# A prefetch hint for the jump back, at the top of the loops over pairs of experts on four engines

## The chip, the cores and the metric

One core of a Trainium2 chip runs one program. The metric is the device time of an execution in microseconds (us); less is better. The core has five engines, each with an instruction stream of its own: TensorE (PE; its weight loads stand under PEld), VectorE (DVE), ScalarE (ACT), GpSimd (POOL) and SyncE (SP). In front of each engine stands a sequencer, which reads the stream in order, does the branches, register operations and waits itself, and hands the rest to the engine. Rows marked "q" behind the engine's name (PEldq, DVEq) are the sequencer's own instructions.

## The reference

One layer of an encoder on 256 tokens of width 1024: an attention part (a 2-D neighbourhood branch and a latent branch, merged by gates) and a mixture of 32 experts, of which each token uses 4. The change lies in the experts:

```python
logits = xf @ w_router + b_router
top_vals, top_idx = lax.top_k(logits, 4)
gates = softmax(top_vals)
...
hcat = xblk @ w1[e] + b1[e]
y = clamped_swiglu(hcat) @ w2[e] + b2[e]
out = sum over the 4 experts of a token of gate * y
```

All is float32. The weights of an expert are w1, 1024x2048, and w2, 1024x1024; each is read once.

## The kernel before, in words

The attention part, the router and the tables (how many tokens each expert has, and which) are straight code up to about 450 us. Then comes the sweep over the experts. It is written as steps `step(e, b)`, where e is the expert and b is its place in a pair (0 or 1). Each engine has its own `step`. Four of them, PE, ACT, DVE and POOL, run their steps through `over_experts_i` (L512): steps 0 and 1 are written out, a loop with i = 1 to 14 runs steps 2i and 2i+1 (L517), and steps 30 and 31 are written out. SP, which issues the transfers of the weights, has a loop of the same shape in `over_experts` (L493), which the change doesn't touch. The loops of the five engines know of each other through semaphores only.

The weights come in units of 1 MB, eight of w1 and four of w2 for an expert, into a ring of 12 slots. SP issues a unit when PE has counted the slot's last unit as done (`unit_done`).

A step of PE (L1653) does this, in order:

- It loads the token counts that it branches on from SBUF into registers (`flag`, L1526, a `value_load` at L1530): the count of expert e, that of expert e + 1, and at b = 0 those of the pairs before and after (four loads), at b = 1 that of its own pair (three loads).
- It waits for `lin_raw` and `glu_made` of the expert, then for `bias_made`, and starts the next expert's sums with the bias (`bias`, products at L1564).
- It runs the eight w1 units of the next expert (L1578), with the combination of the last pair (L1636, L1640) or the transposes of the shares (L1620) between the second and the third unit, at b = 0 also the gathering of the next pair's tokens (L1550).
- It runs the four w2 units of this expert (L1592).
- It waits for `u_made` and transposes the next expert's hidden values (`turn_hidden`, L1607). This is the last work of a step, and in the second step of a pair the last work ahead of the jump back.

Where an expert has more than 64 tokens, a second half of the products is run under `If(count > half_cap)` (L1538); so passes of the loop differ in length with the data.

DVE's step begins with a copy of the expert's result out of PSUM (L1232), ACT's with the other half of it (L918); both wait for the end of the w2 units. POOL's begins with a wait for the first w1 unit of the step and a column for the bias (L731).

```python
count = flag(cnt_i, e)
following = None if last(e) else flag(cnt_i, e + 1)
before = flag(pair_i, e - 1) if b == 0 and not first_step(e) else None
coming = flag(pair_i, e + 2) if b == 0 and not (isinstance(e, int) and e + 2 >= NE) else None
own = flag(pair_i, e) if b == 1 else None
```

Of the kernel before, what the change touches and what calls it, by code (L numbers as in the profile page):

```python
# [43 lines left out]
NE, TOPK = 32, 4  # L44
# [152 lines left out]
def build(nc, x, c, w_ada, b_ada, g_attn_pre, g_attn_post, w_in, b_gate, na_rpb, q_norm_g, kv_norm_g,  # L197
# [21 lines left out]
    with ExitStack() as ctx:  # L219
# [292 lines left out]
        def over_experts_i(eng, step, pair_of):  # L512

            step(0, 0)

            step(1, 1)
            with eng.Fori(1, NE // 2 - 1) as i:  # L517
                pair_of["i"] = i
                step(2 * i, 0)
                step(2 * i + 1, 1)  # L520
            pair_of["i"] = None
            step(NE - 2, 0)
            step(NE - 1, 1)
# [69 lines left out]
        def _(pool):  # L593
# [90 lines left out]
            def sweep(r):  # L684
# [59 lines left out]
                def step(e, b):  # L744
# [7 lines left out]
                    if b == 1 and not last(e):  # L752
                        weights(e + 1, n, first_scalar + 2 * n + 2)

                over_experts_i(pool, step, pair_of)

            pair_of = {"i": None}
# [4 lines left out]
        def _(act):  # L762
# [142 lines left out]
            def sweep(r):  # L905
# [37 lines left out]
                def step(e, b):  # L943
# [9 lines left out]
                    if b == 0 and not (isinstance(e, int) and e + 2 >= NE):  # L953
                        tokens(e // 2 + 1 if isinstance(e, int) else pair_of["i"] + 1)

                over_experts_i(act, step, pair_of)
                result(NE, 0)

# [9 lines left out]
        def _(dve):  # L968
# [257 lines left out]
            def sweep(r):  # L1226
# [33 lines left out]
                def step(e, b):  # L1260
# [4 lines left out]
                    if not last(e):  # L1265
                        activation(e + 1)

                over_experts_i(dve, step, pair_of)
                result(NE, 0)
                add_pair(PAIRS - 1)  # L1270
# [489 lines left out]
```

## Time and profile before

| | |
|---|---|
| median of 3 runs | 1513.8 us |
| lowest, highest | 1513.77, 1515.16 us |
| the profiled execution, its own time | 1514.95 us |
| its span, first to last instruction | 1513.2 us |
| PE busy | 1354.3 us (90%) |
| DVE, ACT, POOL busy | 445.3, 305.8, 188.8 us |
| granted TensorE clock, mean | 0.92 |
| data moved | 469.89 MB, mean 311 GB/s |

[...] The loops begin at about 474 us on PE and end at about 1451 us. In the chain of work that ended last, "issue" is time in which the engine waited for nothing that the profile shows.

### The profile page before, as it was taken

How to read it: one execution, taken by the hardware profiler on the slowest of the kernel's cores; microseconds unless marked ns; L12 is line 12 of the kernel's file. 1: busy time of each engine (PE TensorE's matmuls, PEld its weight loads, DVE VectorE, ACT ScalarE, POOL GpSimd, SP SyncE). 2: the span in 40 equal slices, each digit the busy share in tenths (PEclk: the TensorE clock that was granted, in tenths of full speed). 3: DMA queues.
4: the chain of work that ended last, by engine and by line, in shares of the span. 5: the costliest groups of instructions: out<-in, count | busy, mean ns of one | idle time of the engine just before them, and what ended most of it. 6: DMA issues, size and time to landing. Idle time of an engine off the chain costs nothing.

```text
span 1513.2 us, 17290 instructions
## 1 busy us (share of the span) xinstructions
PE 1354.3 (90%) x6162; PEld 625.0 (41%) x6163; DVE 445.3 (29%) x485; ACT 305.8 (20%) x406; POOL 188.8 (12%) x290
## 2 busy tenths in 40 slices
PE   0499977885789999999999999999999999999995
PEld 0386656674333434343434343333333333343431
DVE  2653677656022112212121212222221222011223
ACT  1143232433111111111111111211211112011112
POOL 4022233201201010110101010101101101010000
PEclk9599787896789999999999999999999999999998
DMA  9745455546489888998888899999999999767892
GB/s 272 281 143 182 153 196 192 202 146 264 156 332 421 347 328 324 369 366 333 320 359 320 308 350 373 423 415 422 422 418 422 422 418 389 300 254 284 316 399 78
DMA packets 77141, 469.89 MB, mean 311 GB/s; under 512 B 7920, under 2 KB 8064, under 8 KB 27408
## 3 DMA queue, kind: packets, MB, share of 16 engines
q1 hardware_dynamic: 74432, 460.10, 78.5%
q0 software_dynamic: 2672, 9.28, 1.9%
q8 instruction: 25, 0.41, 0.1%
q14 instruction: 12, 0.10, 0.0%
HBM read 466.73 MB, written 2.62 MB: 310 GB/s over the span
## 4 chain that ended last, share of the span: by engine, by line
PE 86%; DVE 5%; ACT 3%; DMA 3%; issue 3%; SPq 0%; DVEq 0%; ACTq 0%
PE bank L1578 36%; PE bank L1592 17%; PE bank L1334 9%; PE bank L1550 5%; PE bank L1564 5%; PE bank L1636 5%; DMA t_ring<-in_w_ada 3%; PE bank L1607 1%; PE bank L1454 1%; DVE a_acc L989 1%; ACT t_ring_lo L418 1%; PE bank L1430 1%; PE bank L1620 1%; DVE t_nmx L1100 1%; PE bank L1389 1%
## 5 line engine op out<-in xcount | busy, mean ns | idle before, releaser
L1578 PE MATMUL bank<-a_more_ring,a_tok 128*64 128x512 f32 x1152 | 289.1, 651 | 0.0
L1578 PE MATMUL bank<-t_ring,a_tok 128*64 128x512 f32 x1216 | 268.4, 596 | 0.0
L1592 PE MATMUL bank<-t_ring,a_uT 128*64 128x512 f32 x1152 | 253.2, 593 | 0.7
L1249 DVE TENSOR_SCALAR a_glu<-bank 128x512 f32<-128x512 f32 x64 | 41.8, 689 | 489.6 <-PE bank L1578 489.6
L1578 PEld LDWEIGHTS bank<-a_more_ring,a_tok 128*64 128x64 f32 x1152 | 83.7, 149 | 186.4 <-issue 186.2
L1578 PEld LDWEIGHTS bank<-t_ring,a_tok 128*64 128x64 f32 x1216 | 87.6, 138 | 176.4 <-issue 176.4
L934 ACT ACTIVATE a_lin<-bank 128x512 f32<-128x512 f32 x64 | 38.2, 597 | 599.1 <-PE bank L1578 593.6
L1592 PEld LDWEIGHTS bank<-t_ring,a_uT 128*64 128x64 f32 x1152 | 82.1, 137 | 157.5 <-issue 156.7
L1564 PE MATMUL bank<-a_b1sb,a_bsel 32*64 32x512 f32 x296 | 81.8, 680 | 25.5 <-issue 23.4
L1237 DVE TENSOR_TENSOR a_out_acc<-bank,a_out_acc 128x1024 f32<-128x1024 f32 x32 | 37.7, 1220 | 218.6 <-PE bank L1640 218.6
L1334 PE MATMUL bank<-t_ring_lo,a_hT 128*128 128x512 f32 (+1 forms) x288 | 93.7, 405 | 3.5 <-DVE a_mT_lo L1038 1.8
L1232 DVE COPY a_ys<-bank 64x1024 f32<-64x1024 f32 x32 | 39.3, 1228 | 179.4 <-PE bank L1592 179.4
L1636 PE MATMUL bank<-a_ys,a_wT 128*128 128x512 f32 x168 | 76.3, 602 | 1.4 <-ACT a_ys L918 1.4
L696 POOL COPY a_scW<-t_ptab 128x8 f32 (+1 forms) x16 | 3.0, 190 | 597.2 <-PE bank L1620 597.2
L918 ACT ACTIVATE a_ys<-bank 64x1024 f32<-64x1024 f32 x32 | 32.6, 1017 | 202.9 <-PE bank L1592 202.9
L989 DVE SCALAR_TENSOR_TENSOR a_acc<-t_ring,t_st,a_acc 128x1024 f32<-128x1024 f32 x48 | 65.7, 1369 | 24.4 <-DMA t_ring<-in_w_ada 23.4
L1550 PE MATMUL bank<-a_sel,a_xs_hi 128*128 128x128 f32 x336 | 67.6, 284 | 1.8 <-issue 1.8
L1550 PE MATMUL bank<-a_sel,a_xs_lo 128*128 128x128 f32 x336 | 66.9, 282 | 0.0
L1334 PEld LDWEIGHTS bank<-t_ring_lo,a_hT 128*128 128x128 f32 x288 | 57.9, 205 | 15.8 <-DVE a_mT_lo L1038 2.1
L1300 PE MATMUL bank<-a_acc,t_con 128*128 128x512 f32 x24 | 15.1, 761 | 50.9 <-DVE a_acc L989 50.9
L1550 PEld LDWEIGHTS bank<-a_sel,a_xs_hi 128*128 128x128 f32 x336 | 52.8, 198 | 15.6 <-issue 15.6
L418 ACT ACTIVATE t_ring_lo<-t_ring 128x2048 fp32r<-128x2048 f32 (+2 forms) x25 | 46.8, 1879 | 52.8 <-PE bank L1334 38.6
(212 smaller groups left out, 1256.1 us busy)
## 6 DMA issues: line engine op xcount, KB each, us to landing
t_ring<-in_w SPq DMA_DIRECT2D x256, 1024.0 KB, 9.2
a_more_ring<-in_w SPq DMA_DIRECT2D x128, 1024.0 KB, 7.3
t_ring<-in_w_ada SPq DMA_DIRECT2D x24, 1024.0 KB, 5.2
t_ring<-in_w_in SPq DMA_DIRECT2D x14, 1024.0 KB, 5.3
t_ring<-in_w_out SPq DMA_DIRECT2D x4, 1024.0 KB, 4.8
a_gates<-in_b_gate POOLq DMA_DIRECT2D x2, 1024.0 KB, 26.4
t_ring<-in_w_na_up SPq DMA_DIRECT2D x2, 1024.0 KB, 4.9
t_ring<-in_w_mla_up SPq DMA_DIRECT2D x2, 1024.0 KB, 4.8
```

Of the source, the lines that this page charges most:

```text
L418: act.activation(hi_of(*name)[:, 0:n], unit_at(*name)[:, 0:n], ACT.Copy).then_inc(front_hi, 1)
L934: act.activation(lin[:, g].rearrange("p (j k q) -> p j k q", j=2, k=2), pairs[:, 1, g], ACT.Copy).then_inc(lin_raw, 1)
L989: ins = dve.scalar_tensor_tensor(acc[:, i % 2], src[:, q], st[:, 16 + k:17 + k], acc[:, i % 2], ALU.mult, ALU.add)
L1232: dve.tensor_copy(ys[HALF:P, :, b], psum[HALF:P, 4 * BANK:6 * BANK].rearrange("p (g n) -> p g n", g=2)).then_inc(ys_dve, 1)
L1237: ins = dve.tensor_tensor(out_acc[:, tt], psum[:, (4 + 2 * tt) * BANK:(6 + 2 * tt) * BANK], out_acc[:, tt], ALU.add)
L1249: dve.tensor_scalar(glu[:, g].rearrange("p (j k q) -> p j k q", j=2, k=2), pairs[:, 0, g], LIMIT, None, ALU.min).then_inc(glu_made, 1)
L1334: last_product = pe.matmul(b, lhs, rhs, start=(whole[0] and which == 0 and i == 0 and part == 0), stop=(whole[1] and which == 1 and i == c ...
L1550: ins = pe.matmul(target[:, cc * P:(cc + 1) * P], src[:, tt, k], sel[:, tt, g].rearrange("p x s -> p (x s)"), start=(i == 0 and tt == 0), ...
L1564: pe.matmul(ps[2 * g + c // 2][h * HALF:(h + 1) * HALF], bsel[:, x], b1sb[:, c * BANK:(c + 1) * BANK], start=True, stop=False, skip_group_ ...
L1578: ins = pe.matmul(ps[2 * g + c // 2][h * HALF:(h + 1) * HALF], tok[:, g, k, x], w[:, c * BANK:(c + 1) * BANK], start=False, stop=(k == KD ...
L1592: ins = pe.matmul(ps[4 + g][rows * HALF:(rows + 1) * HALF], uT[:, g, 2 * (blk // 2) + k, blk % 2], w[:, k, part * BANK:(part + 1) * BANK], ...
L1636: pe.matmul(ps[4 + 2 * tt + part][:], wT[:, g, part, tt], ys[:, g, part], start=(g == 0), stop=True, skip_group_check=True)
```

## The change

```diff
             step(1, 1)
-            with eng.Fori(1, NE // 2 - 1) as i:
+            with nc.Fori(1, NE // 2 - 1, engines=[eng.engine], hint_back_edge=True) as i:
                 pair_of["i"] = i
                 step(2 * i, 0)
                 step(2 * i + 1, 1)
```

## Rows read from the trace of the kernel before

**Rows 1.** The page's part 4: the chain that ended last, by engine.

```profile
PE 86%; DVE 5%; ACT 3%; DMA 3%; issue 3%; SPq 0%; DVEq 0%; ACTq 0%
```

**Rows 2.** The chain in order of time, 900 to 1300 us: start, length, what.

```profile
918.02 0.59 PE bank L1607 x4
918.61 1.89 issue
920.50 1.93 PE bank L1564 x8
922.43 5.25 PE bank L1578 x16
...
956.42 0.59 PE bank L1607 x4
957.01 1.86 PE bank L1564 x8
958.87 3.58 PE bank L1578 x16
...
980.36 0.59 PE bank L1607 x4
980.95 1.88 issue
982.83 2.78 PE bank L1564 x8
985.61 6.08 PE bank L1578 x16
```

**Rows 3.** Waits of PE, 470 to 1450 us: total us, times, longest.

```profile
PE bank L1564 <- issue: 21.4, 13, 1.9
```

**Rows 4.** Line 517, the loop, whole span: ns min/median/max, first and last start.

```profile
L517 PEldq FUSED_REGOPS  x14: 59/59/59, 473.6 to 1383.4; - x14
...
L517 POOLq COMPARE_BRANCH  x14: 40/45/57, 532.4 to 1439.2; - x14
...
L517 ACTq COMPARE_BRANCH  x14: 40/45/45, 550.4 to 1446.9; - x14
...
L517 DVEq COMPARE_BRANCH  x14: 50/56/63, 552.8 to 1449.3; - x14
...
L517 PEldq COMPARE_BRANCH  x14: 76/208/214, 554.3 to 1450.9; - x14
```

**Rows 5.** Line 1530, the register loads, 619 to 625 us, columns as before.

```profile
L1530 PEldq FUSED_REGOPS  x7: 51/146/151, 621.2 to 623.5; - x7
L1530 PEldq SEQ_ASSERT  x4: 18/18/18, 621.4 to 623.7; - x4
L1530 PEldq TENSOR_LOAD <-t_cnt_i x2: 295/300/306, 620.8 to 621.6; - x2
L1530 PEldq TENSOR_LOAD <-t_pair_i x2: 298/302/306, 622.3 to 623.1; - x2
```

**Rows 6.** DMA queues, 475 to 555 us: packets, MB, share of 16 engines.

```profile
q1 hardware_dynamic: 3840, 27.99, 89.6%
q8 instruction: 5, 0.08, 0.4%
```

**Rows 7.** All DMA queues that moved anything, 551 to 1440 us.

```profile
q1 hardware_dynamic: 44218, 322.04, 91.7%
```

**Rows 8.** Three stretches: us, PE busy (x), PEclk, DMA share, GB/s.

```profile
957.00:962.40 5.40, 5.40 (x26) 1.00 1.02 426
920.50:927.60 7.10, 7.10 (x24) 0.76 1.01 422
982.80:991.60 8.80, 8.77 (x24) 0.61 1.00 418
```

**Rows 9.** Waits of the other engines, 617 to 631 us: total us, times, longest.

```profile
POOL a_bsel L731 <- PE bank L1578: 18.6, 1, 18.6
ACT a_ys L918 <- PE bank L1592: 4.5, 1, 4.5
...
DVE a_ys L1232 <- PE bank L1592: 1.9, 1, 1.9
```

## The prediction

> **What bounds the kernel now.** I read the chain of work that ended last first. PE holds 86% of it, and 3% is "issue" [rows 1]. The loops over pairs, from 474 to 1451 us, are nearly all PE in that chain, so a change at their top counts by what it does to PE; the other three engines count if they make PE late.
>
> Next I read the same chain in order of time where a pass ends and the next begins [rows 2]. The first pair of joints is regular: PE's last work of a pass is the four transposes of L1607; then stand 1.89 us of "issue" (918.61 us), and then the bias of L1564. Two steps on, at 980.95 us, there are 1.88 us again. Between the two steps of one pass, at 957.01 us, the bias follows the transposes at once. So PE stands still at the jump back and not at the joint that has none. Over all passes the waits of PE show 13 such gaps with 21.4 us together [rows 3]. The loop has 14 passes [rows 4], so one pass begins without a gap.
>
> That a gap stands at the jump invites the reading that the jump is what costs. The sequencer's rows say what fills it. The closing branch itself takes 208 ns when taken and 76 ns at the last pass, when it isn't [rows 4]. Behind it come the register loads of the step: in the gap around 622 us the first starts at 620.8 and the fourth at 623.1 us [rows 5], (623.1 - 620.8) / 3 = 0.77 us from one to the next, so about 4 x 0.77 = 3.1 us for the four. A step with b = 1 has three. PE drains what the sequencer had handed it before the jump while the first two or so are loaded, and the rest is the gap. It is a gap of loads, with one branch in it.
>
> [...] In the first pass, 475 to 555 us, the instruction queue q8 moved 5 packets [rows 6]; from 551 to 1440 us, which holds the taken jumps but the first few hundred ns of the first, no instruction queue moved anything: the one queue listed is q1, that of the weights [rows 7]. [...]
>
> **The change part by part.** [...] A bound from the other side: if the hint made a taken branch as cheap as one not taken, PE would gain 208 - 76 = 132 ns [rows 4] in each of 13 jumps, 1.7 us. I take 0, as the row is of a branch's own work, and there is no transfer behind it.
>
> [...]
>
> What it adds on PE: one sequencer instruction at the top of each pass, between the closing branch and the loads. No row shows this instruction. The nearest is the register operation that now stands first in the loop, at 59 ns [rows 4]. The records don't fill the time: per load the rows add up to 302 + 146 + 18 + 51 = 517 ns [rows 5], against 770 ns from load to load, so (770 - 517) / 4 = 63 ns lie between one record and the next. I take 59 + 63 = 0.12 us. The lower bound is 0 (it runs beside something); the upper one is that of the dearest sequencer instruction here without a load, the taken branch, 208 + 63 = 0.27 us.
>
> It counts in the passes that begin with a gap, as there PE waits for the sequencer and for nothing else: 13 of 14 [rows 3]. 13 x 0.12 = 1.6 us slower, with bounds 0 and 13 x 0.27 = 3.5 us. In the fourteenth the sequencer is ahead of PE, which hides it; without that cover it is 0.12 us more.
>
> What it adds on the other three: the same instruction once per pass. Their closing branches take 45 to 56 ns [rows 4]. ACT then stands idle for 4.5 us and DVE for 1.9 us before they copy the result, both waiting for PE's L1592, and POOL for 18.6 us, waiting for L1578 [rows 9]. 0.12 us lies in each of those waits, so I cost it at nothing. Without that cover it would be 0.12 us for ACT's or DVE's copy of a result, which PE's combination reads only at 985.61 + 6.08 = 991.7 us, 11 us after the w2 units ended [rows 2].
>
> What changes with a longer gap: behind each gap PE's clock falls. Where there is no gap, the bias and the 16 products behind it take 1.86 + 3.58 = 5.44 us, at a granted clock of 1.00, its upper level of 2.4 GHz [rows 2, 8]. Behind the gap of 918.61 us they take 1.93 + 5.25 = 7.18 us at a mean of 0.76, and behind that of 980.95 us 2.78 + 6.08 = 8.86 us at 0.61 [rows 2, 8]: a part of each stretch ran at the lower level, 1.2 GHz. A gap thus costs 1.7 us more in its cheap form and 3.4 us in its dear one, for the same 1.9 us of idling. In the six regular passes from 918 to 1230 us the forms alternate, three and three. Gaps of 2.0 instead of 1.9 us needn't change the mix, but can: one that turns is 1.7 us either way. I take no net change.
>
> The sum: 0 + 1.6 + 0 + 0 = +1.6 us. The profiled execution took 1514.95 us (its span of 1513.2 and 1.75 around it) and would take 1516.5; it was 1.15 above the median, so against the median of 1513.8 the forecast is 1515.4 us. About 0.2%, 3.0 us, is what a measurement of this kernel can tell from no change; this is half of it.
>
> **The rivals.**
>
> 1. *The hint fetches (slower).* If the hint orders the target's block even when it is at hand, every pass brings a transfer on the instruction queue, and PE waits if the new block takes the place of one that it needs next. A packet took 80 x 16 x 0.4% / 5 = 1.0 us [rows 6]. 13 to 14 stalls of 1.0 us and the 1.6 us above give 1529 to 1530; with the dear form of the clock's fall behind half of them, 6 x 1.7 = 10 us more, 1540. For it: nothing shows what the hint does with a target that is there. Against: the 5 packets of a pass stayed for 889 us [rows 6, 7], so there is room for them, and nothing is gained by reading one again. It decides from the first jump on: q8 has packets between 551 and 1440 us or not. Chance 0.10.
> 2. *The clock's falls get dearer (slower).* If the longer gaps turn two or more cheap falls into dear ones, 2 to 6 x 1.7 = 3.4 to 10 us come on top of 1.6: 1519 to 1525. For it: the two forms stand behind gaps of equal length [rows 2, 8], so what decides between them is something that a shift of 0.12 us per pass can move. Against: it can move either way, and the three runs lie within 1.4 us. Chance 0.12.
> 3. *The falls get cheaper (faster).* The same the other way: 3 to 6 x 1.7 = 5 to 10 us less, with the 1.6: 1505 to 1510. Chance 0.06.
> 4. *The jump pays a fetch now (faster).* If each of 13 jumps waited for a packet of 1.0 us [rows 6] that the hint brings early, it is 13 us less and 1.6 more: 1502. [...] Rows 7 speak against it; a fetch that leaves no packet would have to hide in the branch's 208 ns [rows 4], which can't hold 1.0 us. Chance 0.03.
> 5. *The hint does nothing*, or costs no time: 1513.8. Chance 0.07, within the bound of no change.
>
> **How the numbers follow.** The forecast has 0.62. Slower by over 0.2% (above 1516.8) are rivals 1 and 2, 0.22, and a little of the forecast's own upper bound (3.5 us lies just past 3.0), 0.02: 0.24. Faster by over 0.2% are rivals 3 and 4, 0.09. The rest, 0.67, is no change. The range: the bounds of the hint's cost alone give 1513.8 - 1.7 to 1513.8 + 3.5, 1512.1 to 1517.3. To hold 8 in 10 it has to take in most of rival 2, up to four falls turned (1.6 + 6.8): 1522; and one fall turned the other way on the lower side, 1512.1 - 1.6: 1510.5. Left out are rivals 1 and 4, the far part of 2 and most of 3, together just under 2 in 10.
>
> **What would show it.** In the changed kernel's profile a prefetch hint stands on L517 14 times on each of PE's, ACT's, DVE's and POOL's sequencers; on PE its record is 20 to 200 ns. The gaps ahead of L1564 in the waits of PE are still 13 and hold 21.4 + 1.6 = 23 us; the regular one is 2.0 instead of 1.88 us. The branch of L517 stays at about 208 ns, and the instruction queues stay empty from 551 to 1440 us. The waits of ACT, DVE and POOL on PE stay as they are. Wrong would make it: packets on q8 during the loop (rival 1), gaps shorter than 1.88 us (a fetch, or work of the branch, that I didn't see), or bias and first products whose mix of 7.2 and 8.9 us has moved (rivals 2, 3).

## The result and the profile after

The changed kernel takes 1517.1 us (median of 17 runs, 1513.5 to 1519.9), the one before 1513.8 us (17 runs beside them, 1507.3 to 1515.6). The ratio is 1.0029 with a 95% interval of 1.0018 to 1.004: slower by 2.7 to 6.1 us. A second set of runs, told below, gives 1.0021 (1.0012 to 1.003). The forecast was 1515.4 us, in the range of 1510.5 to 1522.

The hint stands where it was expected. This is line 517 of the changed kernel over the whole span, in the columns of [rows 4]:

```profile
L517 POOLq BRANCH_PREFETCH_HINT  x14: 31/31/60, 458.0 to 1355.7; - x14
...
L517 ACTq BRANCH_PREFETCH_HINT  x14: 31/31/55, 465.7 to 1373.6; - x14
...
L517 DVEq BRANCH_PREFETCH_HINT  x14: 39/39/61, 468.1 to 1376.1; - x14
...
L517 PEldq BRANCH_PREFETCH_HINT  x14: 36/36/52, 470.0 to 1383.4; - x14
...
L517 PEldq COMPARE_BRANCH  x14: 85/226/226, 550.9 to 1451.1; - x14
```

The page counts 17346 instructions, as against 17290 before: 56 more, 14 on each of the four engines. At the jump of 978 us the hint starts at 978.38 us, between the closing branch (978.05 us) and the register operation that stood first in the pass before (978.47 us). It is 36 ns long on PE, and the branch that closes the loop has grown from 208 to 226 ns [rows 4]. The branches of L1538 have a median of 209 ns over the span, as against 202; both have grown in every run below with the hint on PE and in none without it.

The waits of PE from 470 to 1450 us, in the columns of [rows 3], and the chain in order of time at the three joints that [rows 2] show (two at a jump, the middle one within a pass):

```profile
PE bank L1564 <- issue: 23.4, 13, 2.1
```

```profile
915.21 0.59 PE bank L1607 x4
915.79 2.06 issue
917.85 2.94 PE bank L1564 x8
920.79 5.92 PE bank L1578 x16
...
955.46 0.59 PE bank L1607 x4
956.05 1.86 PE bank L1564 x8
957.91 3.58 PE bank L1578 x16
...
979.40 0.59 PE bank L1607 x4
979.99 2.04 issue
982.03 2.27 PE bank L1564 x8
984.30 4.89 PE bank L1578 x16
```

The gap at the jump is 2.04 to 2.06 us, 0.16 more than before; the joint within a pass has none, as before. The first jump here has the dear form of the clock's fall behind it (2.94 + 5.92 = 8.86 us) and the second the cheap one (7.16 us), the other way round than before. Their granted clocks are the same two as in [rows 8] (us, PE busy, PEclk, DMA share, GB/s):

```profile
917.80:926.70 8.90, 8.85 (x25) 0.62 1.02 424
982.00:989.10 7.10, 7.07 (x24) 0.76 1.02 423
```

From 551 to 1440 us only the queue of the weights moved anything, as in [rows 7]:

```profile
q1 hardware_dynamic: 44004, 320.43, 91.3%
```

The spans of the two profiled executions mislead here: 1513.2 and 1513.4 us. The changed one came to the bias behind its first jump at 554.9 us, the other at 558.1 us, and that part of the program has no hint in it but in the first pass; over the profiles below this moment lies anywhere from 550 to 560 us. So the stage has to be compared: from the start of the bias behind the first jump back to that of the bias behind the thirteenth, PE took 828.8 us before and 832.2 us after. Those are 3.4 us more, of which the gaps hold 1.7 us. This is the row of their waits in that stretch, before and then after:

```profile
PE bank L1564 <- issue: 18.2, 11, 1.9
```

```profile
PE bank L1564 <- issue: 19.9, 11, 2.1
```

The other 1.7 us is PE's work being slower, with the same 3744 products in either stretch: what the clock's falls cost. The trace's record of the granted clock is in shares of full speed, 1.00 or 0.50 and no other, and not in GHz. It has 61.4 us of this stretch at 0.50, the lower level, before and 3.4 us more after, and 3.4 us at half the speed lose 1.7 us. But they don't stand behind a gap: added up, the falls behind the jumps are as long as before. The new one begins at 812.8 us, behind a joint within a pass that has no gap. These are its products, before and then after (columns of [rows 8]):

```profile
815.20:822.10 6.90, 6.90 (x32) 1.00 0.72 283
```

```profile
812.20:820.90 8.70, 8.70 (x34) 0.80 0.66 260
```

The experiments ask whose hint costs this, whether it is the hint or any delay, and whether the second half belongs to the first.

### The profile page after: what moved, and what is told of

It is laid out like the page before. It is cut to its first block, busy times and chain, and to the rows that moved or that the text cites. A ratio compares the mean times of both kernels' runs of the same rounds, so it can differ in the third digit from the quotient of the medians.

```text
span 1513.4 us, 17346 instructions
## 1 busy us (share of the span) xinstructions
PE 1352.1 (89%) x6162; PEld 622.6 (41%) x6163; DVE 445.2 (29%) x485; ACT 305.9 (20%) x406; POOL 188.6 (12%) x290
## 4 chain that ended last, share of the span: by engine, by line
PE 86%; DVE 5%; issue 3%; ACT 3%; DMA 3%; SPq 0%; DVEq 0%; ACTq 0%
PE bank L1578 36%; PE bank L1592 17%; PE bank L1334 9%; PE bank L1564 5%; PE bank L1550 5%; PE bank L1636 5%; DMA t_ring<-in_w_ada 3%; PE bank L1607 1%; DVE a_acc L989 1%; PE bank L1454 1%; PE bank L1620 1%; PE bank L1430 1%; ACT t_ring_lo L418 1%; DVE t_nmx L1100 1%; PE bank L1389 1%
```

## The experiments

Theory A is that the hint is one more instruction in PE's sequencer, at a place where PE waits for the sequencer. Its rivals are that another engine's hint makes PE late (B), that the hint costs by what it does to fetching and branches (C), and that the jump itself holds PE back, not the loads behind it (D).

**The hint on PE alone, and on the other three alone.**

```diff
+            hinted = eng.engine == mybir.EngineType.PE      # second run: !=
-            with eng.Fori(1, NE // 2 - 1) as i:
+            with nc.Fori(1, NE // 2 - 1, engines=[eng.engine], hint_back_edge=hinted) as i:
```

Expected of PE alone:

> The hint on PE alone; ACT, DVE and POOL have the loop of before. Theory A (the hint is a delay in PE's sequencer, ahead of PE's gap): the time of the whole change, before plus 2 to 6 us; 13 gaps ahead of L1564 with 23.4 us together, the regular one 2.04 to 2.06 us. Rival B (the hints of the other three engines make PE late): before plus at most 1 us, gaps as before, 21.4 us.

Expected of the other three:

> The hint on ACT, DVE and POOL alone; PE has the loop of before. Theory A: the time of before within 0.1%, the regular gap 1.88 us and the 13 gaps 21.4 us together. Rival B: before plus 3 to 6 us.

PE alone gives 1.0041 (1.0028 to 1.0054) of before, the other three 0.9999 (0.999 to 1.0007). The chain of the run with the hint on the three, at the same joints (start, length, what; L1565 is the bias here), shows the gap of before:

```profile
913.47 1.88 issue
915.35 2.13 PE bank L1565 x8
917.48 5.03 PE bank L1579 x16
...
975.77 1.88 issue
977.65 2.99 PE bank L1565 x8
```

and that of the run with the hint on PE the gap of after:

```profile
914.61 2.06 issue
916.67 2.81 PE bank L1565 x8
919.48 6.05 PE bank L1579 x16
...
978.80 2.04 issue
980.84 2.14 PE bank L1565 x8
```

All of the cost is PE's. B has fallen: 42 hints on three engines are not measurable.

**A delay that is no hint.**

```diff
+            spare = eng.alloc_register(f"spare{nc.next_id()}") if ... else None     # on PE alone
             with eng.Fori(1, NE // 2 - 1) as i:
                 pair_of["i"] = i
+                if spare is not None:
+                    for k in range(1):
+                        eng.reg_mov(spare, k)
```

> No hint; PE's loop begins with one move of a constant to a spare register, an instruction of the sequencer of about the hint's length (38 ns where the profile shows one). Theory A (any delay does the same): the regular gap 1.98 us or so, 13 gaps with about 22.7 us, the time 1 to 5 us above before. Rival C (what the hint does to the fetching of instructions or to the branches costs the time, not its slot): the time of before within 0.1%, though the gap is longer.

The gap is 1.97 us and the time 1.0034 (1.002 to 1.0048) of before. A move of a constant to a register that nothing reads costs what the hint costs, within the intervals, though its gaps are 0.08 us shorter than the hint's. So nothing that the hint may do to fetching is needed to explain the time. A small part of C stays: the branches, which the move leaves at 208 and 202 ns, are longer with the hint, and that goes some way to the 0.08 us.

**The loads taken away from the joint.** At the top of a step only the count that the bias branches on is loaded; the other loads are issued after two w1 units.

```diff
-                    count = flag(cnt_i, e)
                     following = None if last(e) else flag(cnt_i, e + 1)
-                    before = ...; coming = ...; own = ...
+                    def later():
+                        return flag(cnt_i, e), ..., ..., ...
...
                         for j in range(8):
+                            if j == COMBINE_AT:
+                                count, before, coming, own = later()
```

> No hint; of PE's four register loads at the top of a step only the count that the bias branches on stays there, the others are loaded ahead of the third w1 unit, with 24 products handed to PE before them. Theory A (the gap is made of loads in the sequencer): no gap ahead of L1564 in the loop, 21.4 us less, and with no fall of the clock behind the joint 1.7 to 3.4 us less in each of 12 to 13 passes: 1513.8 - 21 - 20 to 44 = 1449 to 1473 us. Rival D (the jump itself holds PE back): a gap of over 0.5 us stays at each jump and the time falls by less than 20 us.

It takes 1468.4 us, 0.9706 (0.9692 to 0.9719) of before. No gap is left at any jump. The chain of this run, at two jumps (the groups that begin at 954.95 and 1010.23 us) and at the joint within a pass between them:

```profile
954.95 0.59 PE bank L1607 x4
955.53 1.86 PE bank L1564 x8
957.40 3.58 PE bank L1578 x16
...
986.29 0.59 PE bank L1607 x4
986.87 1.86 PE bank L1564 x8
988.74 3.58 PE bank L1578 x16
...
1010.23 0.59 PE bank L1607 x4
1010.81 1.86 PE bank L1564 x8
1012.68 3.58 PE bank L1578 x16
```

The jump is still there and PE doesn't see it: with one load left, the sequencer ran the branch of L517 at 1008.9 us, 1.9 us before PE began the bias. A gap doesn't need a jump either. The first of the 13 gaps of before stands at the loop's entry, which PE reaches from straight code, and it is as long as those behind a jump; with the hint it has grown like them (before, then after):

```profile
475.30 1.88 issue
```

```profile
471.68 2.04 issue
```

So D has fallen, though the jump has its share in the sequencer's chain: from the start of its branch to that of the first load are about 0.4 us (979.0 to 979.4 us before). Behind the jumps the bias and the first products now run at a granted clock of 1.00 (5.44 us, or 7.06 us where a second half runs). Two falls are left in the loop, at 797 and 1295 us, 6.8 us at 0.50 in all, and no gap of the bias stands ahead of them. It isn't all gain: with PE faster, other waits come up that weren't there before. These are the waits of PE from 420 to 1460 us (total us, times, longest):

```profile
PE bank L1592 <- DMA t_ring<-in_w: 3.3, 6, 0.6
PE bank L1620 <- ACT a_uT L922: 1.7, 1, 1.7
PE bank L1636 <- ACT a_ys L918: 1.4, 1, 1.4
PE bank L1578 <- DMA t_ring<-in_w: 0.8, 2, 0.5
```

**The hint where there is no gap.** The late loads and the hint on all four engines together.

> The late loads of the fourth run, and the hint on all four engines. Theory A (the hint costs only where PE waits for its sequencer): the fourth run's 1468.4 us within 0.15%, no gap ahead of L1564 in the loop. Rival C (the hint costs in itself): 2 to 6 us more than the fourth run.

1468.4 us, 0.9686 (0.9666 to 0.9705) of before: the median of the run without the hint to 0.1 us, and no gap ahead of the bias in the loop. Where PE doesn't wait for its sequencer, 14 hints on PE show no cost. Five executions tell this to about 3 us only, which is no less than what the whole change costs; that there is no gap which a hint could lengthen is the stronger evidence.

**More and less of the gap.** One load more at the top of a step with b = 0, and one load less there (the one for the gathering moved to where it is used); no hint in either.

```diff
+                    fifth = flag(cnt_i, e) if b == 0 else None
```

```diff
-                    coming = flag(pair_i, e + 2) if b == 0 and ... else None
...
                     if b == 0 and not (isinstance(e, int) and e + 2 >= NE):
+                        coming = flag(pair_i, e + 2)
```

> No hint; a fifth register load, used by nothing, at the top of each step with b = 0. Theory A with gaps alone: the regular gap 1.88 + 0.76 = 2.64 us, 13 x 0.76 = 10 us more than before, and up to 10 us from dearer falls of the clock if they follow the gap's length: 1523 to 1533. If the falls don't follow the gap's length: 1521 to 1525.

> No hint; one of the four register loads (the count that the gathering branches on) is moved to where it is used, so three stay at the top of a step with b = 0. Theory A with gaps alone: the regular gap 1.88 - 0.76 = 1.12 us, 10 us less than before: 1503. If shorter gaps also make cheap falls of the clock out of dear ones, or none, up to 30 us less still: 1475 to 1503.

Five loads take 1542.9 us, 1.0183 (1.017 to 1.0197) of before, 10 us past the upper end of what was expected; 4 us of the surplus lie behind the thirteenth jump (130.2 instead of 126.2 us from its bias to the end: 0.6 us of gap at step 30, where the fifth load stands too, and the rest in falls of the clock). Three loads take 1493.2 us, 0.9856 (0.9841 to 0.9871). The gaps are 2.52 and 1.19 us:

```profile
929.01 2.52 issue
931.53 3.05 PE bank L1564 x8
934.58 5.81 PE bank L1578 x16
```

```profile
972.85 1.20 issue
974.05 1.93 PE bank L1564 x8
975.98 5.28 PE bank L1578 x16
```

**The whole change once more**, beside the last three.

> The whole change once more, on this chip, beside the others. Theory A: 2 to 6 us above before, 13 gaps with 23.4 us together, falls of the clock of both forms behind them.

1517.3 us, 1.0021 (1.0012 to 1.003), 13 gaps with 23.4 us.

All profiles in one table. "Loop" is from the start of the bias behind the first jump back to that of the bias behind the thirteenth, "gaps" the idle time before the bias within it by the waits of PE, "rest" their difference, "lower level" the time in the loop at 0.50 by the trace's record of the granted clock; times in us.

| run | median | loop | gaps | rest | lower level |
|---|---|---|---|---|---|
| three loads | 1493.2 | 815.0 | 11.1 | 803.9 | 47.8 |
| before | 1513.8 | 828.8 | 18.2 | 810.6 | 61.4 |
| hint on the other three | 1512.7 | 828.7 | 18.2 | 810.5 | 61.4 |
| a move on PE | 1517.7 | 833.0 | 19.1 | 813.9 | 68.3 |
| hint on PE | 1519.1 | 832.2 | 19.9 | 812.3 | 64.9 |
| the change | 1517.1 | 832.2 | 19.9 | 812.3 | 64.9 |
| the change again | 1517.3 | 832.2 | 19.9 | 812.3 | 64.9 |
| five loads | 1542.9 | 851.4 | 25.7 | 825.7 | 92.2 |
| late loads | 1468.4 | 789.4 | 0 | 789.4 | 6.8 |
| late loads and hint | 1468.4 | 792.4 | 0 | 792.4 | 13.7 |

The rest is the clock: half of the time at the lower level taken off, 779.6 to 780.0 us are left in each of the eight profiles with gaps (with late loads 4 us of other waits stand in the rest too). And over steps of a whole load it follows the gaps: between three and five loads the gaps grow by 14.6 us and the loop by 36.4, 2.5 us for each (1.9 from three to four loads, 3.0 from four to five).

For 0.16 us a joint the link is looser. The three profiles of the hint on PE have the same rest, 1.7 to 1.8 us above the two without it. In two of them one more of the falls behind the jumps lasts 6.8 us instead of 3.4, eight of them and not seven; in the third, the changed kernel's own, the new fall is the one at 812.8 us, behind no gap. The move lies off the line, with 1.6 us more rest than the hint at a shorter gap. A fall more or less is a step of 1.7 us, so one profile of each can't show that a gap longer by 0.16 us made it; the medians, 3.3 and 3.0 us above before in the two sets of the change and 6.2 us in the five runs with the hint on PE alone, only fit it.

## Why the prediction was right, and where it missed

- **What bounds the loop, and what the gap is.** Right. PE stands still for its own sequencer, which loads registers; with the loads moved away no gap is left at the jump (the fourth run), and the loop's entry, behind no jump, has the same gap.
- **Nothing gained at the jump.** Right. The instruction queues moved nothing from 551 to 1440 us before and after, and a rival that had the hint order a fetch in each pass (rival 1) found no packet. No run shows what a hint can save, so the 0 in the sum was the author's estimate; the runs showed a closing branch of 226 instead of 208 ns and no gap that got shorter.
- **The hint's own cost on PE.** 0.12 us were taken, 0.16 us measured at the regular gaps, 2.0 us for 13 of them instead of 1.6. The hint itself takes 0.09 us, from its start to that of the next record (978.38 to 978.47 us); the branches were left out. The branch of L517, which was to stay at 208 ns, grew by 18 ns, and those of L1538 by 7 ns in the median; no row of before had that.
- **Nothing on the other engines.** Right, and shown by the second run.
- **No net change of the clock's falls.** This is the step that failed. I argued that a longer gap can turn a fall either way and took zero. Not every gap has a fall behind it, either: behind that of 0.53 us at the loop's end (before) the granted clock was 1.00 from 1453.4 to 1480 us. The rest of the loop grew by 1.7 us with the change and again in two more profiles, by one fall of the clock each time: rival 2's direction, with one fall's worth instead of two to six. Rival 2 had it behind the jumps; so it stands in the two further profiles, and not in the first. With a whole load more the falls did get dearer, by 15.1 us of rest; whether the hint's 0.16 us do it by the same way stays open.
- **The sum.** 1.6 us were forecast; the loop's profile gives 3.4 (1.7 + 1.7), the medians 3.3, the ratio 4.4 with 2.7 to 6.1. The direction and the range held. That 1517.1 also lies under 1517.3, the bound for the hint's cost alone, is luck: the gaps grew by 2.0 us and not by 3.5. The most likely case, within 0.2%, did not come: 1.0029 lies above, with 1.0018 as its lower bound, and the second set at 1.0021. Slower by over 0.2% had 0.24. A slip in the working moves nothing here: a cheap fall of 1.7 us off 1512.1 is 1510.4, not 1510.5.

## What to carry to other kernels

Look at the instruction queues in the loop before you hint a jump: here they moved nothing from 551 to 1440 us, and the hint was one more instruction, of 36 ns on PE. Such an instruction showed no cost where PE had work handed to it (1468.4 us with the hint and without) and cost time where PE waited for its own sequencer (23.4 instead of 21.4 us of gaps). A gap of PE can cost more than its length: between three and five loads the loop grew by 2.5 us for each us of gap, and its time at a granted clock of 0.50 from 47.8 to 92.2 us. The same reading shows the way to a gain: the loads that make up the gap were moved behind the first products of the step, and the kernel takes 1468.4 us, 3% less than before, with the hint or without.

## What was not expected of the hardware

With the hint, packets of the instruction queue came later. Before, q8 moved 5 packets in the first pass [rows 6] and these between 1440 and 1480 us, around the loop's end:

```profile
q8 instruction: 2, 0.03, 0.3%
```

With the hint, it moved 4 packets in the first pass (471 to 551 us) and these between 1440 and 1480 us:

```profile
q8 instruction: 4, 0.07, 0.3%
```

```profile
q8 instruction: 3, 0.05, 0.5%
```

The total is 25 in both. All four profiles with the hint on PE have it so: no packet just ahead of the first jump, where the six without it have one at 544 to 551 us, and one more at the loop's end. No run shows what the packets hold, or why one of them came later. The gap of PE at the loop's end is 0.69 us, as against 0.53 before, no more than the hint adds elsewhere; so the later packet shows no cost here. Other loops' ends weren't tried.
